# Eight-core streaming encoder step on Trainium2: the first up tile's gate side takes W (inverse · mix) into the same PSUM columns as W x

## The chip, the cores and the metric

The kernel runs as one program on the eight NeuronCores of one Trainium2 chip. Every core computes 128 of the 1,024 prompt frames and one of the eight sample streams, from its own inputs, and no core waits for another. The metric is the device time of the slowest core in microseconds (us). What a measurement of this kernel can tell from no change is about 0.5% of it, 1.9 us.

## The reference, cut to what matters

```python
x = x + rms_norm(mix, norm_g[1])          # mix: output of the three mixers @ w_out

h2 = rms_norm(x, norm_g[2])
gate, val = jnp.split(h2 @ w_up, 2, axis=-1)
gate_c, ffn_conv_new = causal_dwconv(gate, ffn_conv_h, ffn_conv_w, ffn_conv_b)
f = (jax.nn.gelu(gate_c) * val) @ w_down
x = x + rms_norm(f, norm_g[3])
```

`rms_norm(x, g)` is x times the inverse root of the mean of squares of a row, times g. The root belongs to a token, so it can be multiplied in behind a matmul that contracts over channels.

## The kernel before, in words

All operands are fp32 and stand channel-major: 128 channels on the partitions, tokens along the free side. A core holds N = 146 token columns (2 halo frames, 128 own, 16 sample frames), NY = 144 of them without the halo, and KD = 8 channel tiles (k). An fp32 matmul call shows as two MATMUL records in the trace; they are called passes here, so a k tile of one side of an up tile is two passes.

The program is written by hand, engine by engine, and each engine runs its list in the order written. Semaphores are the only order between the engines. Around the change the stages are:

- **mix**. TensorE adds up the output projection of the mixers in three banks (L1583). In between it computes `W x_own_g` for the gate side of the first up tile, from the input x alone (`up_of_input`, L1647), into columns 0 to 145 of bank 4. ScalarE squares the mix (`sq`) and writes `mix_g`, the mix times both gains (L757). A means matrix on TensorE turns the squares into the mean (L1635, L1639), ScalarE takes the root (L746) and VectorE the reciprocal, `inverse0` (L1210).
- **x1_g**. VectorE computes `x1_g = mix_g * inverse0 + x_own_g` in four groups of 1, 2, 3 and 2 channel tiles, two instructions a group (L1237, L1238). The trace calls the tile `x_g`. The second instruction counts up `x1_g_ready`.
- **up(0)**, the first of FT = 24 up tiles. Its gate side was made up of two halves: the `W x` above, and `W mix_g` (L1673), which needs no inverse and stands in columns 290 to 435 of the same bank. VectorE joined them afterwards in `conv0` as `W mix_g * inverse0 + W x` (L1244, L1245). Its value side is `W x1_g` (L1679), k tile by k tile as `x1_g` comes.
- **up(1)**, then the mean of the squares of x1 (L1635), for `inverse1`, then up(2), then down(0) (L1687), and from there up(j) and down(j - 2) in turn to the end. VectorE scales each gate side by `inverse1` (L1254, L1255), convolves it in three instructions (L1256 to L1260), ScalarE takes the gelu (L787), VectorE multiplies (`f`, L1266, L1267), and down(j) waits for that.

Weights come through rings of buffers; SyncE starts a load when the matmuls on the buffer's earlier contents are done.

Of the kernel before, what the change touches and what calls it, by code (L numbers as in the profile page):

```python
# [22 lines left out]
ALU = mybir.AluOpType  # L23
# [6 lines left out]
KD = D // P  # L30
# [3 lines left out]
FH = 2  # L34
# [3 lines left out]
N = T - LO  # L38
NY = OWN + TS
# [60 lines left out]
UP_BANKS = (4, 3, 2)  # L100
# [40 lines left out]
def encoder_step(nc, i, o):  # L141
    with ExitStack() as ctx:
        def sb(name, shape, dt=F32, stack=ctx):
            return stack.enter_context(nc.sbuf_tensor(name, shape, dt))

        def sem(name):
            return ctx.enter_context(nc.semaphore(name))
# [60 lines left out]
        with ExitStack() as s:  # L208
# [9 lines left out]
            with ExitStack() as b:  # L218
                sq = sb("sq", [P, KD, N], F32, b)
                mix_g = sb("mix_g", [P, KD, N], F32, b)  # L220
                x_own_g = sb("x_own_g", [P, KD, N], F32, b)
                tmp = sb("tmp", [P, KD, N], F32, b)
                x1 = sb("x1", [P, KD, N], F32, b)
                x1_g = sb("x1_g", [P, KD, N], F32, b)
                root = sb("root", [P, N], F32, b)
                ssum = sb("ssum", [P, 3, N], F32, b)
                inv = [sb(f"inverse{k}", [P, N], F32, b) for k in range(2)]
                gate_pad = sb("gate_pad", [P, FT, FPAD], F32, b)
                conv = [sb(f"conv{k}", [P, N], F32, b) for k in range(3)]
# [5 lines left out]
        PS = ctx.enter_context(nc.psum_tensor("PS", [P, 8, 512], F32))  # L235
# [44 lines left out]
        ssum_ready, mean_ready, root_ready = sem("ssum_ready"), sem("mean_ready"), sem("root_ready")  # L280
        inverse_ready, y_ready_pool = sem("inverse_ready"), sem("y_ready_pool")
        x1_ready, x1_g_ready, tmp_ready = sem("x1_ready"), sem("x1_g_ready"), sem("tmp_ready")
        mix_g_ready, x_own_g_ready = sem("mix_g_ready"), sem("x_own_g_ready")
        up_done, conv_f_ready = sem("up_done"), sem("conv_f_ready")
        gelu_ready, f_ready = sem("gelu_ready"), sem("f_ready")
# [527 lines left out]
        def _(dve):  # L813
            step = Chain(dve, dve_step)
# [383 lines left out]
            def sum_tiles(k, w):  # L1198

                for b, (d0, n) in enumerate(BANKS3[0:SUMMED[k]]):  # L1200
                    dve.wait_ge(sq_ready, SQ_BEFORE[k] + b + 1)
                    if k >= 1 and b == 0:
                        dve.wait_ge(mean_ready, k)
                    dve.tensor_reduce(ssum[:, b, 0:w], sq[:, d0:d0 + n, 0:w].rearrange("p d c -> p c d"), AX.X, ALU.add)\
                       .then_inc(ssum_ready, 1)

            def invert(k, w):
                dve.wait_ge(root_ready, k + 1)
                dve.reciprocal(inv[k % 2][:, 0:w], root[:, 0:w]).then_inc(inverse_ready, 1)  # L1210
                dve.wait_ge(inverse_ready, k + 1)

            def spread(k, n, w):
                return inv[k % 2][:, 0:w].rearrange("p (a c) -> p a c", a=1).to_broadcast([P, n, w])
# [12 lines left out]
            for d in range(KD):  # L1227
                last = dve.tensor_scalar(x_own_g[:, d, :], x_own[:, d, :], par[:, G0 + 2 * KD + d:G0 + 2 * KD + d + 1], None,
                                         ALU.mult)
# [3 lines left out]
            dve.wait_ge(x_own_g_ready, 1)  # L1233
            for d0, n in ((0, 1), (1, 2), (3, 3), (6, 2)):
                dve.wait_ge(mix_g_ready, d0 + n)
                t = x1_g[:, d0:d0 + n, :]
                step(dve.tensor_tensor(t, mix_g[:, d0:d0 + n, :], spread(0, n, N), ALU.mult))  # L1237
                dve.tensor_tensor(t, t, x_own_g[:, d0:d0 + n, :], ALU.add).then_inc(x1_g_ready, n)  # L1238
            for b, (d0, n) in enumerate(BANKS3):
                normed_plus(0, b, x1[:, d0:d0 + n, :], x_own[:, d0:d0 + n, :]).then_inc(x1_ready, 1)  # L1240
            sum_tiles(1, N)
            dve.wait_ge(up_done, 1)
            ps = PS[:, UP_BANKS[0], :]
            step(dve.tensor_tensor(conv[0][:, :], ps[:, N + NY:2 * N + NY], inv[0][:, :], ALU.mult))  # L1244
            step(dve.tensor_tensor(conv[0][:, :], ps[:, 0:N], conv[0][:, :], ALU.add))  # L1245
            invert(1, N)

            for j in range(FT):
                dve.wait_ge(up_done, j + 1)  # L1250
                ps = PS[:, UP_BANKS[j % 3], :]
                g, c, v = gate_pad[:, j, :], conv[j % 3], val[j % 2]
                gate = c if j == 0 else ps[:, 0:N]
                dve.tensor_tensor(g[:, 0:FH + OWN], gate[:, 0:FH + OWN], inv[1][:, 0:FH + OWN], ALU.mult)  # L1254
                step(dve.tensor_tensor(g[:, FPAD - TS:FPAD], gate[:, FH + OWN:N], inv[1][:, FH + OWN:N], ALU.mult))  # L1255
                step(dve.tensor_scalar(c[:, :], g[:, 0:N], par[:, FCW + j:FCW + j + 1], par[:, FCB + j:FCB + j + 1],  # L1256
                                       ALU.mult, ALU.add))
                step(dve.scalar_tensor_tensor(c[:, :], g[:, 1:1 + N], par[:, FCW + FT + j:FCW + FT + j + 1], c[:, :],
                                              ALU.mult, ALU.add))
                dve.scalar_tensor_tensor(c[:, :], g[:, 2:2 + N], par[:, FCW + 2 * FT + j:FCW + 2 * FT + j + 1], c[:, :],  # L1260
                                         ALU.mult, ALU.add).then_inc(conv_f_ready, 1)
                step(dve.tensor_tensor(v[:, 0:NY], ps[:, N:N + NY], inv[1][:, FH:N], ALU.mult))
                dve.wait_ge(gelu_ready, j + 1)
                if j >= 3:
                    dve.wait_ge(down_done, j - 2)
                dve.tensor_tensor(f[j % 3][:, 0:OWN], c[:, 0:OWN], v[:, 0:OWN], ALU.mult)  # L1266
                dve.tensor_tensor(f[j % 3][:, OWN:NY], c[:, N - TS:N], v[:, OWN:NY], ALU.mult).then_inc(f_ready, 1)  # L1267
# [8 lines left out]
        def _(pe):  # L1276
# [118 lines left out]
            for g in range(2):  # L1395
                n = KD // X_PARTS[g]
# [144 lines left out]
            for n, (kind, j) in enumerate(OUTS):  # L1541
# [11 lines left out]
                elif kind == "bk":  # L1553
                    w = BKW // 2
                    channels(u, j, [(PS[:, b0 + c, 0:w], slice(BK0 + c * w, BK0 + (c + 1) * w)) for c in range(2)], (kind, j))
                elif kind in ("y", "fq", "bq"):
                    raw_arrived(pe, u)
                    w = raw[u % 2][:, 0:UNIT].rearrange("p (k c) -> p k c", k=KD)
                    for t in range(2):
                        for k in range(KD):  # L1560
                            last = pe.matmul(PS[:, b0 + t, 0:N], w[:, k, t * P:(t + 1) * P], h_own[:, k, :],  # L1561
                                             start=k == 0, stop=k == KD - 1)
# [78 lines left out]
            def up_of_input():  # L1641

                pe.wait_ge(direct_loaded[NWO], 16)
                pe.wait_ge(x_own_g_ready, 1)
                w = direct[NWO][:, 0:UNIT].rearrange("p (s k c) -> p s k c", s=2, k=KD)
                for k in range(KD):
                    pe.matmul(PS[:, UP_BANKS[0], 0:N], w[:, 0, k, :], x_own_g[:, k, :], start=k == 0, stop=k == KD - 1,  # L1647
                              skip_group_check=True)

            for d in range(KD):  # L1650
                if d == KD - 1:
                    up_of_input()
                    mean_of_sums(0, N, 2)
                mix_out(d, BY_BAND if d < KD - 1 else BY_LRU + BY_FORGET + BY_BAND)
# [6 lines left out]
            def up(j):  # L1661
                r = NWO + j
                pe.wait_ge(direct_loaded[r % RING], 16 * (r // RING + 1))
                if j == 2:
                    pe.wait_ge(tmp_ready, 3)
                if j >= 3:
                    pe.wait_ge(f_ready, j - 2)
                w = direct[r % RING][:, 0:UNIT].rearrange("p (s k c) -> p s k c", s=2, k=KD)
                ps = PS[:, UP_BANKS[j % 3], :]
                if j == 0:  # L1670
                    for k in range(KD):
                        pe.wait_ge(mix_g_ready, k + 1)
                        pe.matmul(ps[:, N + NY:2 * N + NY], w[:, 0, k, :], mix_g[:, k, :], start=False, stop=k == KD - 1,  # L1673
                                  skip_group_check=True)
                for side, k in [(side, k) for side in range(1 if j == 0 else 0, 2) for k in range(KD)]:
                    if j == 0 and side == 1:
                        pe.wait_ge(x1_g_ready, k + 1)
                    cols = slice(0, N) if side == 0 else slice(FH, N)
                    last = pe.matmul(ps[:, side * N:N + side * NY], w[:, side, k, :], x1_g[:, k, cols],  # L1679
                                     start=j > 0 and side == 0 and k == 0, stop=k == KD - 1, skip_group_check=True)  # L1680
                last.then_inc(up_done, 1)

            def down(j):
# [7 lines left out]
                if j < FT - 1:  # L1691
                    last.then_inc(down_done, 1)

            up(0)
            up(1)
            mean_of_sums(1, N, 3).then_inc(mean_ready, 1)
            for j in range(2, FT):
                up(j)
                down(j - 2)
# [142 lines left out]
```

## Time and profile before

| | |
|---|---|
| time, median of 3 runs (lowest to highest) | 386.19 us (384.61 to 386.72) |
| time of the profiled execution | 387.35 us |
| its span on the slowest core, core 5 | 385.4 us |
| spans of the eight cores | 381.8 to 385.4 us |
| TensorE matmul busy | 364.6 us, 95% of the span |
| VectorE, ScalarE, GpSimd busy | 53%, 38%, 4% of the span |

A matmul record's duration is modelled from its issue to its end; records overlap, and the start-to-start distance is what one pass costs in a row of them.

### The profile page before, as it was taken

The numbers are of one execution on the slowest core, as the hardware profiler recorded it, in microseconds if no ns is written. First come the engines' busy times: TensorE is split into PE (matmuls) and PEld (weight loads), VectorE is DVE, ScalarE is ACT, GpSimd is POOL, SyncE is SP. The second block draws the span as 40 slices with busy tenths as digits, with TensorE's granted clock in tenths as the row PEclk, the third lists the DMA queues.
The fourth block names the chain that finished last, engine by engine and source line by source line (L and its number), as shares of the span: only waits on it lengthen the run. The fifth ranks groups of instructions, "written<-read, shape, count | busy, mean of one in ns | idle before, by whom it ended". The sixth has DMA issues, their size and how long they took to land.

```text
span 385.4 us, 6853 instructions; the slowest of 8 cores (381.8 to 385.4 us)
## 1 busy us (share of the span) xinstructions
PE 364.6 (95%) x2873; PEld 340.0 (88%) x2873; DVE 202.8 (53%) x501; ACT 146.2 (38%) x257; POOL 14.1 (4%) x23
## 2 busy tenths in 40 slices
PE   1999999999999999999999998999999999999991
PEld 1879998997998997598877997999999999999990
DVE  2699779186299267274456229742342432433425
ACT  2496534766952765706465361200000000000032
POOL 0000000000000000001054000000000000000002
PEclk9999999999999999989999999999999999999996
DMA  7993035001220320744299999977878788730001
GB/s 166 292 331 130 2 111 220 0 2 53 78 90 1 111 109 10 234 162 143 58 318 351 305 331 330 334 222 298 263 248 293 253 269 274 253 118 0 2 7 61
DMA packets 14934, 65.82 MB, mean 171 GB/s; under 512 B 1952, under 2 KB 3748, under 8 KB 9784
## 3 DMA queue, kind: packets, MB, share of 16 engines
q1 hardware_dynamic: 14904, 65.38, 51.4%
q8 instruction: 23, 0.38, 0.4%
q14 instruction: 7, 0.06, 0.0%
HBM read 63.88 MB, written 1.50 MB: 170 GB/s over the span
## 4 chain that ended last, share of the span: by engine, by line
PE 85%; DMA 4%; DVE 3%; ACT 2%; issue 2%; SPq 1%; POOL 1%; DVEq 0%; POOLq 0%
PE PS L1679 23%; PE PS L1317 17%; PE PS L1330 13%; PE PS L1687 12%; PE PS L1376 4%; PE PS L1583 4%; PE PS L1561 3%; DMA x_in<-in_x 3%; PE PS L1297 2%; PE PS L1481 2%; DMA mask_x<-in_bmask_x 1%; PE PS L1390 1%; PE PS L1529 1%; DVE inverse L1210 1%; PE PS L1443 1%
## 5 line engine op out<-in xcount | busy, mean ns | idle before, releaser
L1679 PE MATMUL PS<-x_g,direct 128*128 128x144 f32 (+1 forms) x496 | 64.6, 287 | 1.2 <-DVE x_g L1238 1.2
L1679 PEld LDWEIGHTS PS<-x_g,direct 128*128 128x128 f32 x496 | 62.4, 189 | 2.0 <-DVE x_g L1238 2.0
L787 ACT ACTIVATE conv<-conv 128x146 f32<-128x146 f32 x24 | 7.8, 325 | 120.8 <-DVE conv L1260 120.8
L1687 PE MATMUL PS<-f,dn 128*128 128x144 f32 x384 | 50.7, 286 | 0.2 <-DVE f L1267 0.2
L1687 PEld LDWEIGHTS PS<-f,dn 128*128 128x128 f32 x384 | 48.5, 190 | 0.4 <-issue 0.4
L1254 DVE TENSOR_TENSOR gate_pad<-PS,inverse 128x130 f32<-128x130 f32 x23 | 6.7, 293 | 71.8 <-PE PS L1679 71.8
L1679 PE MATMUL PS<-x_g,raw 128*128 128x146 f32 (+1 forms) x256 | 32.9, 286 | 0.0
L1679 PEld LDWEIGHTS PS<-x_g,raw 128*128 128x128 f32 x256 | 32.2, 189 | 0.0
L645 ACT ACTIVATE gate_r<-PS,par 64x348 f32<-64x348 f32 x24 | 13.1, 547 | 30.0 <-PE PS L1297 29.9
L1317 PEld LDWEIGHTS PS<-h_lo,w_hi 128*128 128x128 f32 x128 | 20.9, 188 | 1.6 <-issue 1.6
L1317 PEld LDWEIGHTS PS<-h_hi,w_lo 128*128 128x128 f32 x128 | 20.9, 188 | 1.6 <-issue 1.6
L1317 PE MATMUL PS<-h_lo,w_hi 128*128 128x384 f32 (+1 forms) x128 | 22.3, 328 | 0.0
L1317 PE MATMUL PS<-h_hi,w_lo 128*128 128x384 f32 (+1 forms) x128 | 22.2, 328 | 0.0
L1317 PE MATMUL PS<-h_hi,w_hi 128*128 128x384 f32 (+1 forms) x128 | 22.2, 328 | 0.0
L1317 PEld LDWEIGHTS PS<-h_hi,w_hi 128*128 128x128 f32 x128 | 20.9, 188 | 0.0
L1376 PE MATMUL PS<-h_hi,w_hi 128*128 128x384 f32 (+1 forms) x48 | 11.1, 371 | 10.0 <-ACT h_hi L551 10.0
L1330 PEld LDWEIGHTS PS<-w_hi,h_hi 128*128 128x128 f32 x128 | 16.8, 194 | 2.9 <-issue 2.9
L1330 PE MATMUL PS<-w_hi,h_hi 128*128 128x260 f32 (+1 forms) x128 | 19.1, 293 | 0.0
L1330 PE MATMUL PS<-w_lo,h_hi 128*128 128x260 f32 (+1 forms) x128 | 18.6, 290 | 0.0
L1376 PEld LDWEIGHTS PS<-h_hi,w_hi 128*128 128x128 f32 x48 | 8.3, 211 | 11.4 <-issue 9.7
L1330 PE MATMUL PS<-w_hi,h_lo 128*128 128x260 f32 (+1 forms) x128 | 18.0, 283 | 0.0
L1330 PEld LDWEIGHTS PS<-w_lo,h_hi 128*128 128x128 f32 x128 | 17.1, 197 | 0.0
(222 smaller groups left out, 572.0 us busy)
## 6 DMA issues: line engine op xcount, KB each, us to landing
direct<-in_wup SPq DMA_DIRECT2D x16, 1024.0 KB, 6.8
dn<-in_wdn SPq DMA_DIRECT2D x24, 512.0 KB, 6.1
raw<-in_win SPq DMA_DIRECT2D x8, 1024.0 KB, 6.3
raw<-in_wup SPq DMA_DIRECT2D x8, 1024.0 KB, 6.8
raw<-in_wo SPq DMA_DIRECT2D x2, 1024.0 KB, 8.2
cum_all<-cum_dram SPq DMA_DIRECT2D x2, 1024.0 KB, 8.1
direct<-in_wo SPq DMA_DIRECT2D x2, 1024.0 KB, 13.2
x_in<-in_x SPq DMA_DIRECT2D x4, 384.0 KB, 9.4
```

The costliest lines, as they stand in the source:

```text
L645: last = act.activation(dst[rows, cols], PS[src, bank, 0:LC], ACT.Sigmoid, bias=par[rows, bias + j:bias + j + 1])
L787: act.activation(conv[j % 3][:, :], conv[j % 3][:, :], ACT.Gelu_apprx_tanh).then_inc(gelu_ready, 1)
L1254: dve.tensor_tensor(g[:, 0:FH + OWN], gate[:, 0:FH + OWN], inv[1][:, 0:FH + OWN], ALU.mult)
L1297: last = pe.matmul(PS[out, bank, 0:LC], gate_w[lower, gate, j, lower], xconvs[j % 2][lower, LC * c:LC * (c + 1)], start=True, stop=True)
L1317: last = pe.matmul(out, weight(u, wp)[:, k, t * P:(t + 1) * P], halves[ap][:, k, cols], start=(m == 0 and k == 0), stop=(m == 2 and k == K ...
L1330: last = pe.matmul(out, halves[ap][:, k, cols], weight(u, wp)[:, k, 0:width], start=(m == 0 and k == 0), stop=(m == 2 and k == KD - 1))
L1376: last = pe.matmul(PS[:, 3 * t + g, 0:w], weight(0, wp)[:, k, t * P:(t + 1) * P], halves[ap][:, k, c0:c0 + w], start=(m, k) == (0, 0), sto ...
L1481: last = pe.matmul(flat[rows, cols], lhs, rhs, start=start, stop=stop, skip_group_check=True)
L1561: last = pe.matmul(PS[:, b0 + t, 0:N], w[:, k, t * P:(t + 1) * P], h_own[:, k, :], start=k == 0, stop=k == KD - 1)
L1583: last = pe.matmul(mixed_of(d), w[:, k, (d % 2) * P:(d % 2 + 1) * P], mix[:, k, :], start=(d % 3 == 0 or d == KD - 1) and k == BY_LRU[0], ...
L1679: last = pe.matmul(ps[:, side * N:N + side * NY], w[:, side, k, :], x1_g[:, k, cols], start=j > 0 and side == 0 and k == 0, stop=k == KD - ...
L1687: last = pe.matmul(down_of(d), dn[j % DOWN_RING][:, d * P:(d + 1) * P], f[j % 3][:, :], start=j == 0 and d % 3 == 0, stop=j == FT - 1, ski ...
```

## The change

The separate product `W mix_g` and VectorE's two joining instructions go. VectorE's first instruction of a group now writes `mix_g * inverse0` back into `mix_g` and counts up a new semaphore, `mix_scaled_ready`; the second adds `x_own_g` as before. TensorE adds `W (inverse0 · mix)` onto the open accumulation of `W x` (columns 0 to 145), k tile by k tile, in turn with the value side of the same k tile. The number of matmuls is the same, and `gate` of tile 0 is now read from PSUM like that of every other tile.

```diff
--- before.py
+++ after.py
@@ -280,6 +280,7 @@
         ssum_ready, mean_ready, root_ready = sem("ssum_ready"), sem("mean_ready"), sem("root_ready")
         inverse_ready, y_ready_pool = sem("inverse_ready"), sem("y_ready_pool")
         x1_ready, x1_g_ready, tmp_ready = sem("x1_ready"), sem("x1_g_ready"), sem("tmp_ready")
+        mix_scaled_ready = sem("mix_scaled_ready")
         mix_g_ready, x_own_g_ready = sem("mix_g_ready"), sem("x_own_g_ready")
         up_done, conv_f_ready = sem("up_done"), sem("conv_f_ready")
         gelu_ready, f_ready = sem("gelu_ready"), sem("f_ready")
@@ -1233,16 +1234,13 @@
             dve.wait_ge(x_own_g_ready, 1)
             for d0, n in ((0, 1), (1, 2), (3, 3), (6, 2)):
                 dve.wait_ge(mix_g_ready, d0 + n)
-                t = x1_g[:, d0:d0 + n, :]
-                step(dve.tensor_tensor(t, mix_g[:, d0:d0 + n, :], spread(0, n, N), ALU.mult))
-                dve.tensor_tensor(t, t, x_own_g[:, d0:d0 + n, :], ALU.add).then_inc(x1_g_ready, n)
+                m = mix_g[:, d0:d0 + n, :]
+                dve.tensor_tensor(m, m, spread(0, n, N), ALU.mult).then_inc(mix_scaled_ready, n)
+                dve.wait_ge(mix_scaled_ready, d0 + n)
+                dve.tensor_tensor(x1_g[:, d0:d0 + n, :], m, x_own_g[:, d0:d0 + n, :], ALU.add).then_inc(x1_g_ready, n)
             for b, (d0, n) in enumerate(BANKS3):
                 normed_plus(0, b, x1[:, d0:d0 + n, :], x_own[:, d0:d0 + n, :]).then_inc(x1_ready, 1)
             sum_tiles(1, N)
-            dve.wait_ge(up_done, 1)
-            ps = PS[:, UP_BANKS[0], :]
-            step(dve.tensor_tensor(conv[0][:, :], ps[:, N + NY:2 * N + NY], inv[0][:, :], ALU.mult))
-            step(dve.tensor_tensor(conv[0][:, :], ps[:, 0:N], conv[0][:, :], ALU.add))
             invert(1, N)
 
 
@@ -1250,7 +1248,7 @@
                 dve.wait_ge(up_done, j + 1)
                 ps = PS[:, UP_BANKS[j % 3], :]
                 g, c, v = gate_pad[:, j, :], conv[j % 3], val[j % 2]
-                gate = c if j == 0 else ps[:, 0:N]
+                gate = ps[:, 0:N]
                 dve.tensor_tensor(g[:, 0:FH + OWN], gate[:, 0:FH + OWN], inv[1][:, 0:FH + OWN], ALU.mult)
                 step(dve.tensor_tensor(g[:, FPAD - TS:FPAD], gate[:, FH + OWN:N], inv[1][:, FH + OWN:N], ALU.mult))
                 step(dve.tensor_scalar(c[:, :], g[:, 0:N], par[:, FCW + j:FCW + j + 1], par[:, FCB + j:FCB + j + 1],
@@ -1644,7 +1642,7 @@
                 pe.wait_ge(x_own_g_ready, 1)
                 w = direct[NWO][:, 0:UNIT].rearrange("p (s k c) -> p s k c", s=2, k=KD)
                 for k in range(KD):
-                    pe.matmul(PS[:, UP_BANKS[0], 0:N], w[:, 0, k, :], x_own_g[:, k, :], start=k == 0, stop=k == KD - 1,
+                    pe.matmul(PS[:, UP_BANKS[0], 0:N], w[:, 0, k, :], x_own_g[:, k, :], start=k == 0, stop=False,
                               skip_group_check=True)
 
             for d in range(KD):
@@ -1669,15 +1667,16 @@
                 ps = PS[:, UP_BANKS[j % 3], :]
                 if j == 0:
                     for k in range(KD):
-                        pe.wait_ge(mix_g_ready, k + 1)
-                        pe.matmul(ps[:, N + NY:2 * N + NY], w[:, 0, k, :], mix_g[:, k, :], start=False, stop=k == KD - 1,
+                        pe.wait_ge(mix_scaled_ready, k + 1)
+                        pe.matmul(ps[:, 0:N], w[:, 0, k, :], mix_g[:, k, :], start=False, stop=k == KD - 1,
                                   skip_group_check=True)
-                for side, k in [(side, k) for side in range(1 if j == 0 else 0, 2) for k in range(KD)]:
-                    if j == 0 and side == 1:
                         pe.wait_ge(x1_g_ready, k + 1)
+                        last = pe.matmul(ps[:, N:N + NY], w[:, 1, k, :], x1_g[:, k, FH:N], start=False, stop=k == KD - 1,
+                                         skip_group_check=True)
+                for side, k in [(side, k) for side in range(2 if j > 0 else 0) for k in range(KD)]:
                     cols = slice(0, N) if side == 0 else slice(FH, N)
                     last = pe.matmul(ps[:, side * N:N + side * NY], w[:, side, k, :], x1_g[:, k, cols],
-                                     start=j > 0 and side == 0 and k == 0, stop=k == KD - 1, skip_group_check=True)
+                                     start=side == 0 and k == 0, stop=k == KD - 1, skip_group_check=True)
                 last.then_inc(up_done, 1)
 
             def down(j):
```

On TensorE, at up(0). Before, the eight calls on `mix_g` stand ahead of the eight on `x1_g` (`x_g`), behind the two of the mean of squares:

```order
L1639 MATMUL PS<-sq,cst 128x146 [waits sq_ready] x2
L1673 MATMUL PS<-mix_g,direct 128x146 [waits mix_g_ready,direct_loaded4]
L1673 MATMUL PS<-mix_g,direct 128x146 [waits mix_g_ready] x7
L1679 MATMUL PS<-x_g,direct 128x144 [waits x1_g_ready] x8
L1679 MATMUL PS<-x_g,direct 128x146 [waits direct_loaded5]
```

The same place in the changed kernel, whose line numbers are a little lower:

```order
L1637 MATMUL PS<-sq,cst 128x146 [waits sq_ready] x2
L1671 MATMUL PS<-mix_g,direct 128x146 [waits mix_scaled_ready,direct_loaded4]
L1674 MATMUL PS<-x_g,direct 128x144 [waits x1_g_ready]
L1671 MATMUL PS<-mix_g,direct 128x146 [waits mix_scaled_ready]
L1674 MATMUL PS<-x_g,direct 128x144 [waits x1_g_ready]
```

The pair goes on for all eight k tiles. The calls on `mix_g` wait for VectorE's scaled product now, where they waited for ScalarE's unscaled one, and each stands just ahead of the value side of its k tile.

On VectorE, between the sums of squares of x1 and the first gate tile, before:

```order
L1204 TENSOR_REDUCE ssum<-sq 128x146 [waits sq_ready] x2
L1244 TENSOR_TENSOR conv<-PS,inverse 128x146 [waits up_done]
L1245 TENSOR_TENSOR conv<-PS,conv 128x146 [waits dve_step]
L1210 RECIPROCAL inverse<-root 128x146 [waits root_ready,dve_step]
L1254 TENSOR_TENSOR gate_pad<-conv,inverse 128x130 [waits up_done,inverse_ready]
```

And in the changed kernel:

```order
L1205 TENSOR_REDUCE ssum<-sq 128x146 [waits sq_ready] x2
L1211 RECIPROCAL inverse<-root 128x146 [waits root_ready]
L1252 TENSOR_TENSOR gate_pad<-PS,inverse 128x130 [waits up_done,inverse_ready]
L1253 TENSOR_TENSOR gate_pad<-PS,inverse 128x16
L1254 TENSOR_SCALAR conv<-gate_pad,par 128x146 [waits dve_step]
```

The two joining instructions ahead of the reciprocal are gone, and nothing else in VectorE's order moved.

## Rows read from the trace of the kernel before

**Rows 1.** Cores: span and mean granted TensorE clock, three of the eight.

```profile
core 1: 384.6 us, clock 0.988
...
core 2: 382.4 us, clock 0.992
...
core 5: 385.4 us, clock 0.988
```

**Rows 2.** Timeline of TensorE, core 5: start, length, line, tiles, records [idle before].

```profile
228.94 1.06 PE L1639 MATMUL PS<-sq,cst 128*128 128x146 f32 x4
229.84 2.16 PE L1673 MATMUL PS<-mix_g,direct 128*128 128x146 f32 x16
232.27 0.51 PE L1679 MATMUL PS<-x_g,direct 128*128 128x144 f32 x2 [0.27 <-DVE x_g L1238]
233.21 0.76 PE L1679 MATMUL PS<-x_g,direct 128*128 128x144 f32 x4 [0.43 <-DVE x_g L1238]
234.45 5.65 PE L1679 MATMUL PS<-x_g,direct 128*128 128x144 f32 x42 [0.48 <-DVE x_g L1238]
239.94 0.91 PE L1635 MATMUL PS<-ssum,cst 128*128 128x146 f32 x6
```

**Rows 3.** Timeline of VectorE, core 5, the same stretch.

```profile
230.46 1.07 DVE L1210 RECIPROCAL inverse<-root 128x146 f32<-128x146 f32 x1 [4.45 <-ACT root L746]
231.56 0.31 DVE L1237 TENSOR_TENSOR x_g<-mix_g,inverse 128x146 f32<-128x146 f32 x1
231.90 0.31 DVE L1238 TENSOR_TENSOR x_g<-x_g,x_own_g 128x146 f32<-128x146 f32 x1
232.13 0.46 DVE L1237 TENSOR_TENSOR x_g<-mix_g,inverse 128x292 f32<-128x292 f32 x1
232.69 0.46 DVE L1238 TENSOR_TENSOR x_g<-x_g,x_own_g 128x292 f32<-128x292 f32 x1
233.07 0.61 DVE L1237 TENSOR_TENSOR x_g<-mix_g,inverse 128x438 f32<-128x438 f32 x1
233.78 0.62 DVE L1238 TENSOR_TENSOR x_g<-x_g,x_own_g 128x438 f32<-128x438 f32 x1
...
234.87 0.46 DVE L1238 TENSOR_TENSOR x_g<-x_g,x_own_g 128x292 f32<-128x292 f32 x1
...
239.96 0.30 DVE L1244 TENSOR_TENSOR conv<-PS,inverse 128x146 f32<-128x146 f32 x1
240.29 0.31 DVE L1245 TENSOR_TENSOR conv<-PS,conv 128x146 f32<-128x146 f32 x1
```

**Rows 4.** Chain that ended last, core 5: start, us, what.

```profile
240.89 0.39 ACT root L746
...
245.05 2.20 PE PS L1687 x16
```

**Rows 5.** Waits of TensorE from 245 us to the end: us, times, longest.

```profile
PE PS L1635 <- DVE ssum L1204: 0.5, 1, 0.5
PE PS L1687 <- DVE f L1267: 0.2, 1, 0.2
```

**Rows 6.** Busy time by stretch, core 5: PE, PEld, DVE, ACT, POOL, clock, DMA.

```profile
162.00:164.00 2.00, 2.00 (x9) 0.76 (x9) 1.97 (x2) 0.00 (x0) 0.00 (x0) 1.00 0.93 295
164.00:166.00 2.00, 2.00 (x11) 2.00 (x12) 1.90 (x6) 0.00 (x0) 0.00 (x0) 0.54 0.89 377
166.00:168.00 2.00, 2.00 (x13) 2.00 (x13) 2.00 (x1) 0.00 (x0) 0.00 (x0) 0.60 0.04 16
...
375.00:380.00 5.00, 1.86 (x11) 1.21 (x10) 3.10 (x5) 2.96 (x10) 0.96 (x1) 0.92 0.00 0
```

**Rows 7.** Timeline of TensorE, core 5: passes of 256 columns.

```profile
165.48 1.91 PE L1330 MATMUL PS<-w_lo,h_hi 128*128 128x256 f32 x8
...
169.26 1.11 PE L1330 MATMUL PS<-w_lo,h_hi 128*128 128x256 f32 x8
```

**Rows 8.** Busy time by stretch, core 5, the stage of the change.

```profile
229.00:240.00 11.00, 9.68 (x70) 8.66 (x70) 9.06 (x19) 3.08 (x8) 0.00 (x0) 1.00 1.01 334
```

## The prediction, made before the changed kernel had run

> **What bounds the kernel now.** I read the cores first, then the chain of waits, then the timelines of the stage that the change touches. TensorE is busy for 364.6 of 385.4 us. From 245 us to the end it waits for another engine for 0.7 us in all [rows 5], so after that point the kernel is TensorE's list run off without holes, and whatever delays its start there delays the end by as much. The reader should see that the change lives just ahead of that stretch, from 229 to 245 us, in the one place where TensorE does wait: for VectorE.
>
> The timeline of TensorE [rows 2] has this order: the last mean of squares ends at 230.00 (228.94 + 1.06), the 16 passes of `W mix_g` run from 229.84 to 232.00, and then come three short holes of 0.27, 0.43 and 0.48 us, in which it waits for `x1_g`. Beside it VectorE [rows 3] has the reciprocal from 230.46 to 231.53 and then the four groups. So `W mix_g` runs while the inverse is being made. Its 2 us cost nothing before: they lie in a hole that TensorE would have had anyway.
>
> **The change on TensorE: a cover is taken away.** The gate products now need the scaled mix. VectorE's first instruction of the first group starts at 231.56 and takes 0.31, so the first gate pass can start at 231.87, plus 0.05 of signal (x1_g ready at 232.21, its first pass at 232.27): 231.92. From 230.00 to 231.92 TensorE has nothing to do, a hole of 1.92 us that is new. The number of passes is the same, so the 16 gate passes now stand among the 16 value passes.
>
> Prices: one pass in a row costs 0.123 us (16 passes of `W mix_g`: (2.16 - 0.29) / 15 = 0.125, and the 42 at 234.45 the same once a hole of 0.2 in them is taken out), a k tile of one side 0.246. A start after a hole costs 0.10 more: two passes take 0.51 where 0.29 + 0.12 = 0.41 would do, four take 0.76 instead of 0.66 [rows 2].
>
> VectorE's own times stay: the same eight instructions of the same shapes, one writes in place. I cost that at nothing, since L1238 already wrote in place over `x_g` at the speed of L1237 beside it (0.46 and 0.46) [rows 3]. The signals are then: scaled mix of k 0 at 231.87, k 1 and 2 at 232.59, k 3 to 5 at 233.68, k 6 and 7 before 234.87; x1_g at 232.21, 233.15, 234.40, 235.33. Following TensorE through them:
> - gate 0 from 231.92, value 0 from 232.27, gate 1 from 232.64: single pairs, each with a hole before it.
> - value 1 from 233.20, then gate 2, value 2, gate 3 without a hole, 0.10 + 4 x 0.246 = 1.08, done by 234.29 and so inside the old wait.
> - value 3 cannot start before x1_g at 234.45, just as now. From here nine k tiles are left (value 3 to 7 and gate 4 to 7), all ready in time: 0.10 + 9 x 0.246 = 2.31, up(1) starts at 236.76.
>
> Before, five k tiles were left at 234.45, with the wait for k 6 and 7 between them: 0.10 + 5 x 0.246 = 1.33, and x1_g of k 6 at 235.39 against 235.29 where its first pass would have been, which with its own 0.10 of start makes a hole of 0.20; up(1) started at about 235.98. Four gate tiles more, 0.98, less the hole of 0.20 that they fill: **+0.78 us**. Check: 42 passes and three means later L1635 starts at 239.94 [rows 2], and 239.94 - 32 x 0.1235 = 235.99.
>
> That 0.78 goes straight on. The mean of squares of x1, the root at 240.89 and the whole chain to `f` follow TensorE's L1635, and down(0) starts at 245.05 behind `f` [rows 4]. VectorE's sums for it are ready in time, so everything after up(1) moves by 0.78.
>
> **The change on VectorE: two instructions gone.** L1244 and L1245 took 0.30 and 0.31, from 239.96 to 240.60 [rows 3]. The reciprocal behind them waits for the root, which ScalarE starts at 240.89 [rows 4], so they ended 0.3 us ahead of even its start. They were hidden: worth 0. The first gate tile reading PSUM instead of `conv0` is worth under 0.01 (the other gate tiles take 0.29 for what took 0.30 here). No DMA is added or moved; ring loads start behind up tiles, which move together with what needs them, and TensorE waits for no load after 245 us [rows 5].
>
> **The clock.** This is the second term, and the larger one. Over 229 to 240 us the granted clock is 1.00 [rows 8]. It falls to 0.50 in two places of this trace. At the end it falls during 375 to 380 us (0.92 over that stretch), in which TensorE had 11 records and 1.86 of 5.00 us busy, with holes between them. And on core 5 it falls at about 164 us, where the stretch before shows 2.00 of 2.00 us busy, but with nine records and weight loads of only 0.76 us; 164 to 166 has 0.54 and 166 to 168 has 0.60 [rows 6]. That makes (1 - 0.54) x 2 / 0.5 + (1 - 0.60) x 2 / 0.5 = 3.4 us at half clock, after which it is 1.00 again. In that time passes of 256 columns took 1.91 us for eight where later eight took 1.11 [rows 7], from start to start about 0.21 against 0.12. By that ratio, 1.8 to 2, a pass of 0.123 becomes 0.22 to 0.246; I take the upper one. Cores 1 and 5 have such a mean clock, 0.988, and spans of 384.6 and 385.4; core 2, at 0.992, has 382.4 [rows 1]: an early fall marks the slowest cores.
>
> After the change TensorE does this between the last L1639 pass and 233.2: a hole of 1.92 us and three lonely pairs. That is as thin as the tail in which the clock fell; before, the 16 passes of `W mix_g` lay here. I expect the clock to fall once here on most cores, late in the thin part or just behind it, between 232.4 and 233.6, as the two falls in rows 6 came behind thin work, and to stay down for 3.4 us. Bounds of the cost: nothing, if it falls so early that the low stretch ends with the waits; and if all 3.4 us lie over dense work, 3.4 / 0.246 = 14 passes with 0.12 us more each, **1.7 us**. Following core 5 with 0.246 a pass from 232.4 to 235.8: gate 1 from 232.64 (0.20 to start), its and value 1's passes end at 233.8, then gate 2, value 2, gate 3, value 3 by 235.8, and the eight tiles left at full clock take 1.97, to 237.8 instead of 236.8: 1.0. A fall at 233.6 gives 1.4 the same way. I take 1.1: the slowest cores count, and 1.0 is core 5's.
>
> The Trainium skill ("TensorE: Matmul & The Clock Gate", The HAM clock gate) has the clock fall back after TensorE has been idle for a while, and throttled operation cost its kernels much where every tile waited for a long DMA. Passes spread through this stage break up its idle time, so by that rule it would keep its clock and the sum would end at +0.78. The row at 162 us, fully busy ahead of a fall, does not agree with it, so here the measurement weighs more.
>
> **Sum.** 387.35 is the profiled execution's time; 0.78 + 0 + 1.1 gives 389.2 for it. It lies 1.2 us over the median of the runs, 386.19, and I add the same to the median: 386.2 + 1.9 = **388.1 us**, 0.49% over it. About 0.5% (1.9 us) is what a measurement here can tell from no change, so the forecast itself lies on that edge.
>
> **Rivals.**
> - The clock does not fall. Then only the lost cover counts: 386.2 + 0.78 = 387.0. For it: the clock did hold over three holes here before. Against it: the rows at 162 and 375 us. Chance 0.17; the skill's rule above is its reason.
> - Slower, beyond doubt: the clock falls where work is dense, from about 234.3 on, so that all 14 passes pay, 0.78 + 1.7 = 2.5: 388.7; or the slowest core gets it twice. It decides from a fall later than 233.8. Chance 0.09.
> - Faster: VectorE's two instructions are on the path after all. It would need the root to come before they end. They are 0.6 us, but TensorE itself waits only 0.2 for `f` [rows 5], so it gains at most 0.2, and only if the gate passes cost nothing: 386.0. To show as faster it would also need luck with the clock's early fall at 164 us, absent in more runs than before (384.6 was the lowest of three). Chance 0.04.
> - The forecast, lost cover and one fall: 0.70, with a range of its own of 387.2 to 388.9.
>
> **How the numbers follow.** The 0.70 splits around 388.1: 0.35 above it, 0.35 below. Slower by over 0.5% is 0.35 + 0.09 = 0.44; within it 0.35 + 0.17 + 0.01 = 0.53; faster 0.03. For 8 in 10, the range reaches down through the first rival to 386.4 (387.0 less 0.6 for executions without the early fall) and up to 389.2 (388.7 plus 0.5 for the other bound of the start of the fall).
>
> **What would show it.** The chain up to 231.5 unchanged; TensorE idle for about 1.9 us up to the first gate pass; no L1244 and L1245 and a reciprocal that still waits for the root; up(1) at least 0.78 later, measured from the reciprocal; and in the stretch from 232 to 237 us a granted clock well under 1.00 on most cores, with 0.25 us from pass to pass. If the clock stays 1.00 there, my second term is wrong. If up(1) starts less than 0.7 later with the clock at 1.00, the first is. If down(0) does not move with L1635, something else was binding it.

## The result and the profile after

The ratio of the changed kernel to the one before is **1.0046, interval 1.0027 to 1.0064**; the forecast was 388.1 / 386.19 = 1.0049. Eight of the 14 executions of the changed kernel ran in a slower state of the chip, at 411.6 to 414.8 us, and are left out; the other six took 386.08 to 388.61 us (median 387.6). So the change makes the kernel about 1.8 us slower, an effect at the edge of what can be told from none.

The profiled execution took 386.93 us, its slowest core is core 3. TensorE around up(0) there (start, length, line, tiles, records, idle before), which answers to [rows 2]:

```profile
226.68 1.06 PE L1637 MATMUL PS<-sq,cst 128*128 128x146 f32 x4
229.75 0.49 PE L1671 MATMUL PS<-mix_g,direct 128*128 128x146 f32 x2 [2.01 <-DVE mix_g L1238]
230.07 0.44 PE L1674 MATMUL PS<-x_g,direct 128*128 128x144 f32 x2
230.38 0.71 PE L1671 MATMUL PS<-mix_g,direct 128*128 128x146 f32 x2
...
232.07 0.68 PE L1674 MATMUL PS<-x_g,direct 128*128 128x144 f32 x2
232.55 0.69 PE L1671 MATMUL PS<-mix_g,direct 128*128 128x146 f32 x2
...
235.23 0.41 PE L1671 MATMUL PS<-mix_g,direct 128*128 128x146 f32 x2
235.47 0.41 PE L1674 MATMUL PS<-x_g,direct 128*128 128x144 f32 x2
235.72 4.12 PE L1678 MATMUL PS<-x_g,direct 128*128 128x146 f32 x32
239.67 0.91 PE L1633 MATMUL PS<-ssum,cst 128*128 128x146 f32 x6
```

The reader should see three things: the new hole of 2.01 us; in the middle one side of a k tile every 0.48 us (232.07 to 232.55); and at the end one every 0.24 (235.23 to 235.47). Busy time by stretch of the same core (length, PE, PEld, DVE, ACT, POOL, granted clock, DMA), where [rows 8] had 1.00 throughout:

```profile
226.60:229.70 3.10, 1.00 (x6) 0.56 (x5) 1.44 (x3) 1.50 (x5) 0.00 (x0) 1.00 0.96 328
229.70:231.70 2.00, 1.95 (x9) 1.70 (x10) 1.79 (x5) 0.00 (x0) 0.00 (x0) 0.72 1.02 348
231.70:233.70 2.00, 2.00 (x10) 2.00 (x9) 1.86 (x5) 0.00 (x0) 0.00 (x0) 0.50 1.11 352
233.70:235.70 2.00, 2.00 (x17) 2.00 (x16) 1.97 (x4) 0.81 (x2) 0.00 (x0) 0.93 0.91 274
```

Core 6 is the one core of the eight on which the clock stayed at 1.00 in this stage, a comparison that the trace itself supplies. Its TensorE:

```profile
226.01 1.06 PE L1637 MATMUL PS<-sq,cst 128*128 128x146 f32 x4
229.08 0.49 PE L1671 MATMUL PS<-mix_g,direct 128*128 128x146 f32 x2 [2.01 <-DVE mix_g L1238]
...
233.84 4.12 PE L1678 MATMUL PS<-x_g,direct 128*128 128x146 f32 x32
237.80 0.91 PE L1633 MATMUL PS<-ssum,cst 128*128 128x146 f32 x6
```

From the first pass of the mean of squares to the second mean of sums it takes 237.80 - 226.01 = 11.79 us here; before, 239.94 - 228.94 = 11.00 [rows 2], on all eight cores. That is the lost cover: 0.79. The other seven cores take 12.69 to 13.20: the clock's fall, 0.9 to 1.4 more.

### The profile page after: what moved, and what is told of

Read it like the earlier page. It is cut to its first block, busy times and chain, and to the rows that moved or that the text cites. A ratio compares the mean times of both kernels' runs of the same rounds, so it can differ in the third digit from the quotient of the medians.

```text
span 385.1 us, 6853 instructions; the slowest of 8 cores (383.2 to 385.1 us)
## 1 busy us (share of the span) xinstructions
PE 365.0 (95%) x2873; PEld 340.6 (88%) x2873; DVE 203.8 (53%) x499; ACT 146.3 (38%) x257; POOL 13.4 (3%) x23
## 4 chain that ended last, share of the span: by engine, by line
PE 91%; DVE 2%; DMA 2%; ACT 2%; SPq 2%; issue 0%; DVEq 0%
PE PS L1678 23%; PE PS L1315 17%; PE PS L1328 13%; PE PS L1686 12%; PE PS L1581 5%; PE PS L1374 4%; PE PS L1559 3%; PE PS L1295 2%; PE PS L1479 2%; DMA x_in<-in_x 2%; PE PS L1441 2%; PE PS L1527 1%; PE PS L1497 1%; PE PS L1388 1%; SPq L369 1%; DVE inverse L1211 1%
## 5 line engine op out<-in xcount | busy, mean ns | idle before, releaser
L1678 PE MATMUL PS<-x_g,direct 128*128 128x146 f32 (+1 forms) x480 | 61.7, 286 | 0.0
L1678 PEld LDWEIGHTS PS<-x_g,direct 128*128 128x128 f32 x480 | 60.3, 189 | 0.0
```

## The experiments

A core's early part varies, by up to 3.6 us between the cores of the kernel before (its first pass of the mean of squares starts at 225.34 to 228.94 us), most of it on cores with the clock's other fall, at 162 to 165 us; so whole spans compare badly. The table has distances on TensorE that have this out: **A**, from the first pass of the mean of squares to up(1); **B**, from the last 28 mix passes to the second mean of sums. Both repeat within 0.02 us over cores wherever the clock stays up.

| kernel | A, us | B, us | clock falls here on | ratio to before (interval) |
|---|---|---|---|---|
| before | 7.04 | 16.98 | no core | |
| changed | 7.83; 8.74 to 9.25 | 17.77; 18.67 to 19.18 | 7 of 8 | 1.0046 (1.0027 to 1.0064) |
| e1_filler | 7.83 | 17.77 | none | 1.0025 (1.0013 to 1.0036) |
| e2_no_mix | 7.74 to 8.07 | 17.67 to 19.24 | 8 of 8 | 1.0048 (1.0029 to 1.0067) |
| e3_moved | 7.74 | 15.93 | none | 0.9985 (0.9970 to 0.9999) |
| e4_spread | 7.00 | 15.18 | none | 0.9946 (0.9926 to 0.9965) |
| e5_joins | 7.83; 8.76 to 9.24 | 17.77; 18.70 to 19.18 | 6 of 8 | a single execution, 387.37 us |
| e6_group | 7.36; 8.77 to 9.00 | 17.30; 18.70 to 18.94 | 7 of 8 | 1.0043 (1.0026 to 1.0059) |
| e7_group_moved | 7.28 | 15.46 | none | 0.9957 (0.9943 to 0.9971) |
| e8_best | 6.68 | 14.62 | none | 0.9928 (0.9916 to 0.9940) |
| e9_both | 6.96 | 14.91 | none | 0.9946 (0.9933 to 0.9959) |

**e1_filler: the hole filled with work that nobody needs.**

```diff
                 if j == 0:
+                    for k in range(KD):
+                        pe.matmul(ps[:, N + NY:2 * N + NY], w[:, 0, k, :], x_own_g[:, k, :], start=False, ...)
                     for k in range(KD):
                         pe.wait_ge(mix_scaled_ready, k + 1)
```

> The changed kernel with 16 passes of W x_own_g added in TensorE's hole ahead of the first gate product (into columns 290 to 435 of the bank, read by nobody). Theory (lost cover 0.78 us plus one fall of the clock, 0.9 to 1.4 us): the filler costs nothing by itself, the clock stays at 1.00 over the stage on every core, the distance from the last L1637-type passes (mean of squares) to up(1) is 7.8 us on all cores as on core 6 of the changed kernel, where seven others had 8.7 to 9.25; time 0.3 to 0.4% below the changed kernel, ratio to before 1.001 to 1.003. Rival (the order of the passes or the in-place write costs the time, the clock is a by-product): distance stays near 9 us, ratio 1.0045 or more.

TensorE of core 5 in this kernel, by start and length:

```profile
227.20 1.06 PE L1637 MATMUL PS<-sq,cst 128*128 128x146 f32 x4
228.10 2.16 PE L1670 MATMUL PS<-x_own_g,direct 128*128 128x146 f32 x16
230.18 0.52 PE L1674 MATMUL PS<-mix_g,direct 128*128 128x146 f32 x2
...
235.03 1.16 PE L1681 MATMUL PS<-x_g,direct 128*128 128x146 f32 x8
```

The busy time of the same core over the second half of the former hole and the passes behind it, columns as above:

```profile
229.00:231.00 2.00, 2.00 (x16) 1.73 (x14) 1.83 (x5) 0.50 (x2) 0.00 (x0) 1.00 1.07 352
```

A is 7.83 on every core (235.03 - 227.20 here), and the clock stays at 1.00. Sixteen useless passes shorten this stage by 0.9 to 1.4 us on the seven cores that had the fall. The ratio goes the same way, from 1.0046 to 1.0025, by less than the 0.3 to 0.4% that I expected, and the two intervals overlap a little; the distances are the firm evidence. What is left is the cover alone: 0.79 / 385.4 = 0.2%. The rival is out: order and in-place write are as in the changed kernel, and A is not near 9.

**e2_no_mix: the cover taken from the kernel before, no pass added.** This kernel leaves the mix out of the gate side of tile 0.

```diff
-                    for k in range(KD):
-                        pe.wait_ge(mix_g_ready, k + 1)
-                        pe.matmul(ps[:, N + NY:2 * N + NY], w[:, 0, k, :], mix_g[:, k, :], start=False, ...)
+                    pe.wait_ge(mix_g_ready, KD)
```

> The kernel before without the 16 passes of W mix_g (the gate side of tile 0 then lacks the mix; VectorE still reads the columns). No pass is added anywhere; only the cover goes and a hole of about 2.2 us stands in its place. If passes alone counted, the time would be that of before (ratio 1.000) or less. Theory: the clock falls behind the hole on most cores and costs 0.7 to 1.3 us by itself, distance from the mean of squares to up(1) 7.8 to 8.3 us against 7.05 before, ratio 1.002 to 1.0035. Rival (a thin stretch does not bring the clock down, it was the extra passes behind it): clock 1.00, distance 7.05, ratio 1.000.

TensorE of core 1 in this kernel:

```profile
225.66 1.06 PE L1639 MATMUL PS<-sq,cst 128*128 128x146 f32 x4
229.08 0.48 PE L1676 MATMUL PS<-x_g,direct 128*128 128x144 f32 x2 [2.36 <-DVE x_g L1238]
229.93 9.16 PE L1676 MATMUL PS<-x_g,direct 128*128 128x144 f32 x46 [0.36 <-DVE x_g L1238]
238.92 0.91 PE L1635 MATMUL PS<-ssum,cst 128*128 128x146 f32 x6
```

And its busy time by stretch, the granted clock last but two:

```profile
229.40:232.80 3.40, 3.04 (x13) 2.61 (x12) 3.15 (x7) 0.00 (x0) 0.00 (x0) 0.51 1.00 323
232.80:236.00 3.20, 3.20 (x15) 3.20 (x15) 3.13 (x7) 1.59 (x3) 0.00 (x0) 0.50 1.00 343
```

Sixteen passes fewer, and the kernel is slower by 0.5%, above what I expected. On cores 1, 6 and 7 the clock stays down into up(1), about twice as long as elsewhere. From the first pass of the mean of squares to the second mean of sums the eight cores take 11.69 to 13.26 us (238.92 - 225.66 here) against 11.00. Work that lies in a hole is worth more than nothing.

**e3_moved: the hole filled with needed work.** The `W x_own_g` passes stood ahead of the last mix tile, on the path to the mean.

```diff
             for d in range(KD):
-                if d == KD - 1:
-                    up_of_input()
-                    mean_of_sums(0, N, 2)
                 mix_out(d, ...)
+            mean_of_sums(0, N, 2)
 ...
             mean_of_squares(0, N, 7).then_inc(mean_ready, 1)
+            up_of_input()
```

> The changed kernel with the 16 passes of W x_own_g moved from ahead of the last mix tile into the hole ahead of the first scaled product, and the two means of sums moved behind the last mix tile. Theory: the mean of squares comes up to 1.97 us earlier (ScalarE, free at 227.4 on core 5 of before, may hold it back by 0.3 to 0.4), the hole is filled with work that was needed anyway, the clock stays at 1.00, and the lost cover of 0.78 remains: net -1.6 + 0.8 = -0.8 to -1.2 us against before, ratio 0.997 to 0.998. Rival (the place of W x_own_g mattered because ScalarE and VectorE need its time): the mean does not come earlier and the ratio is 1.002 or more.

B is 1.05 us shorter than before and the clock holds on all cores. 1.05 us less would be a ratio of 0.9973; it came out at 0.9985, above my range, with 0.9973 inside its interval.

**e4_spread: the same in the kernel before, into every hole.** Each entry below names a value tile and the k tiles of `W x_own_g` that go ahead of it.

```diff
+            INPUT_BEFORE = {0: (1, 2), 1: (2, 4), 3: (4, 8)}
 ...
                     if j == 0 and side == 1:
+                        if k in INPUT_BEFORE:
+                            input_tiles(*INPUT_BEFORE[k])
                         pe.wait_ge(x1_g_ready, k + 1)
```

> The kernel before (separate W mix product, two joining instructions on VectorE) with W x_own_g moved too: k tile 0 ahead of W mix, k tile 1 ahead of the first value tile, 2 and 3 ahead of the second, 4 to 7 ahead of the fourth, where TensorE waits for x1_g. Theory: all three holes and the cover are full, no pass waits but for the last x1_g, clock 1.00, the mean comes 1.6 us earlier and nothing is given back: -1.5 to -1.9 us, ratio 0.995 to 0.996, so the old structure beats the new one in the same place by 0.8 us. Rival (VectorE's joins become the bound once TensorE is not): reciprocal of the second norm waits for them and the gain is under 1.2 us.

TensorE of core 0:

```profile
224.44 0.41 PE L1650 MATMUL PS<-x_own_g,direct 128*128 128x146 f32 x2
224.69 2.16 PE L1676 MATMUL PS<-mix_g,direct 128*128 128x146 f32 x16
226.68 0.41 PE L1650 MATMUL PS<-x_own_g,direct 128*128 128x146 f32 x2
226.93 0.45 PE L1684 MATMUL PS<-x_g,direct 128*128 128x144 f32 x2
227.22 0.66 PE L1650 MATMUL PS<-x_own_g,direct 128*128 128x146 f32 x4
227.81 0.76 PE L1684 MATMUL PS<-x_g,direct 128*128 128x144 f32 x4
228.40 1.16 PE L1650 MATMUL PS<-x_own_g,direct 128*128 128x146 f32 x8
```

There is no idle time in brackets left. B is 1.80 us shorter than before, and the ratio is 0.9946. The old structure with its cover is 0.75 us better than the new one in e3_moved (15.18 against 15.93), though the two runs also differ in where the moved passes stand.

**e5_joins: the two joining instructions put back into the changed kernel.**

```diff
             sum_tiles(1, N)
+            dve.wait_ge(up_done, 1)
+            ps = PS[:, UP_BANKS[0], :]
+            step(dve.tensor_tensor(conv[0][:, :], ps[:, 0:N], inv[0][:, :], ALU.mult))
+            step(dve.tensor_tensor(conv[0][:, :], ps[:, 0:N], conv[0][:, :], ALU.add))
             invert(1, N)
```

> The changed kernel with the two joining instructions of VectorE put back at their place as idle work (they read the finished gate columns and write conv0, which is overwritten before it is read). Theory (they were hidden): up(1) and the second mean of sums stand where they stand in the changed kernel for the same clock; from that mean to down(0) it takes 5.03 us in the changed kernel and 5.11 in the one before on every core, and the 0.08 comes back because the reciprocal waits for two semaphores again: 5.11. Rival (the 0.08 comes from the first gate tile reading PSUM): 5.03.

The chain that ended last, in the changed kernel, from root to reciprocal:

```profile
240.62 0.39 ACT root L747
241.01 0.02 issue
241.04 1.08 DVE inverse L1211
```

The same piece of the chain in e5_joins:

```profile
240.98 0.39 ACT root L747
241.38 0.03 issue
241.40 0.02 DVEq L1210
241.43 0.04 issue
241.47 1.08 DVE inverse L1211
```

From the second mean of sums to down(0) it takes 5.10 us again (5.03 in the changed kernel). The two instructions themselves are hidden, as forecast; what they cost was the second semaphore that the reciprocal waited for. e8_best below bears this out: it keeps both instructions, takes the semaphore away, and has 5.03.

**e6_group and e7_group_moved: gate and value tiles in VectorE's groups, not k tile by k tile**, without and with `W x_own_g` in the hole. The edit, shortened:

```diff
-                    for k in range(KD):
-                        (gate k, value k)
+                    for d0, n in ((0, 1), (1, 2), (3, 3), (6, 2)):
+                        for k in range(d0, d0 + n): (gate k)
+                        for k in range(d0, d0 + n): (value k)
```

> The changed kernel with the passes of up(0) ordered by VectorE's groups of 1, 2, 3 and 2 k tiles: all gate tiles of a group, then all its value tiles, in place of k tile by k tile. The waits for x1_g of the second and fourth group then have gate work in front of them. Theory: after the last long wait seven k tiles are left where nine were, so from the mean of squares to up(1) 7.3 to 7.4 us at full clock instead of 7.83; the hole of 1.9 us stays, so the clock still falls on most cores (8.2 to 8.8). Ratio 1.001 to 1.003. Rival (the order within up(0) does not matter, since TensorE is the bound): 7.83 and 1.0045.

> Both: order by groups, and W x_own_g in the hole. Theory: 7.2 to 7.3 us from the mean of squares to up(1) with the clock at 1.00 on all cores, and the mean as early as in the run with W x_own_g moved alone, so 0.45 us better than that one: ratio 0.996 to 0.9975 (that run: 0.9985, interval 0.997 to 0.9999).

On the one core where the clock held, A is 7.36: the order wins 0.47 of the 0.79. Where it fell, A is up to 9.00, so the fall costs 1.4 to 1.6 here and not 0.9 to 1.4. A likely reason, not tested by itself, is that this order has fewer waits in which slower passes cost nothing. The time did not improve: 1.0043, where I expected at most 1.003, and A above the 8.2 to 8.8 that I expected. With the hole filled the same 0.47 arrives in full: B 15.46 against 15.93. The ratio, 0.9957, is a little better than my range; its interval just touches that of e3_moved.

**e8_best: e4_spread, with ScalarE's scaling of `tmp` 3 to 5 behind the root, and one semaphore less ahead of the reciprocal.** The edit, shortened:

```diff
-                for d in range(d0, d0 + n):
-                    last = times_g(1, d, tmp[:, d, :], mixed_of(d))
+                if d0 == 0:
+                    (as before; for tiles 3 to 5 the same behind norm_root and mix_scaled(7, 1))
 ...
-            step(dve.tensor_tensor(conv[0][:, :], ps[:, 0:N], conv[0][:, :], ALU.add))
+            dve.tensor_tensor(conv[0][:, :], ps[:, 0:N], conv[0][:, :], ALU.add).then_inc(joined, 1)
             invert(1, N)
+            dve.wait_ge(joined, 1)
 ...
-                dve.wait_ge(up_done, j + 1)
+                if j > 0:
+                    dve.wait_ge(up_done, j + 1)
```

> The spread version of the kernel before, with two more edits: ScalarE scales tmp of tiles 3 to 5 after the root in place of ahead of the last squares, and VectorE's second reciprocal waits for the root alone (the join is waited for one instruction later). Theory: the last squares come 0.5 to 0.6 us earlier, since ScalarE and no longer TensorE set them, and the reciprocal 0.07: another 0.6 us, -2.4 to -2.6 us against before, ratio 0.993 to 0.994. Rival (tmp comes too late for VectorE): the waits for tmp take the place and nothing is won over 0.9946.

ScalarE of core 0; the last two squares have only one scaling (`mix_g`) between them, and the root follows:

```profile
222.41 0.37 ACT L770 ACTIVATE sq<-PS 128x146 f32<-128x146 f32 x1
222.58 0.47 ACT L757 ACTIVATE mix_g<-PS,stat 128x146 f32<-128x146 f32 x1
223.12 0.29 ACT L770 ACTIVATE sq<-PS 128x146 f32<-128x146 f32 x1
224.11 0.38 ACT L746 ACTIVATE root<-PS,stat 128x146 f32<-128x146 f32 x1 [0.71 <-PE PS L1645]
```

B is another 0.56 shorter, 5.03 us from the second mean of sums to down(0), and the ratio 0.9928, just better than my range: 2.8 us under the kernel before.

**e9_both: the changed kernel with all of it.**

> The changed kernel's way of adding W (inverse mix) in PSUM, with everything the other runs found: order by groups, W x_own_g in the hole, ScalarE's tmp of tiles 3 to 5 behind the root. Against the best version of the old way it differs only in the cover: 5.85 us from the reciprocal to up(1) where that has 5.57. Theory: 1.11 us from the mean of squares to the reciprocal as there, 0.28 us more behind it, clock 1.00 over the stage on all cores: ratio 0.9935 to 0.9945, at most 0.3 us behind the best version of the old way (0.9928). Rival (the saved VectorE instructions pay once TensorE is no longer late): ratio 0.9925 or less.

B is 14.91 against 14.62, the 0.29 of cover that the group order does not win back. The ratio, 0.9946, is a little above my range; its interval overlaps that of e8_best. No run here shows an advantage of adding in PSUM.

## Where the prediction was right, and where it missed

- **The cover.** "+0.78" for four more k tiles behind the last wait, less the hole that they fill: measured 7.83 - 7.04 = 0.79 on core 6 and on all eight cores of e1_filler. The hole came out at 2.01 against 1.92: the first gate pass of core 3 starts 0.15 behind the scaled mix (229.60 to 229.75), where I had put 0.05. It cost nothing, since the last wait, for `x1_g` of k tile 3, came where I had it.
- **The clock.** I expected one fall on most cores, late in the thin part or just behind it, that is 3.5 to 4.7 us after the first pass of the mean of squares (232.4 and 233.6 less 228.94), at 1.0 to 1.4 us. It fell on 7 of 8 cores, 3.0 to 4.7 us after that pass, and cost 0.9 to 1.4, more the later it came. On cores 2 and 5 it came sooner than I had allowed, about where the first gate pass starts: on core 2 TensorE is idle from 227.5 to 228.4, and the granted clock is 0.50 from 228.4 to 231.8. My doubling of a pass to 0.246 us at half clock shows as (232.55 - 232.07) / 2 = 0.24. e1_filler takes the fall away and leaves the cover, e2_no_mix takes the cover away without adding a pass and brings the fall.
- **The total.** Both terms are borne out by the distances. That the ratio agrees to 0.0003, with an interval of about 0.0019 to each side, is in part luck.
- **VectorE's two instructions at 0.** This step missed by a little: they are hidden, but down(0) came 0.07 to 0.08 earlier relative to the mean. I had read that they ended before the root, and not that their step semaphore stayed in the reciprocal's wait, as VectorE's order ahead of the prediction shows (`root_ready,dve_step`). The row between the root and the reciprocal would have told its price.
- **In place, DMA.** Nothing showed: the eight group instructions take 0.31, 0.46, 0.61 us as in [rows 3], and TensorE waits 0.7 us for other engines behind 245 us, as in [rows 5].
- **The first rival.** With no fall of the clock the time would have been 387.0; the clock fell on seven cores of eight. The Trainium skill ("TensorE: Matmul & The Clock Gate", The HAM clock gate) has the clock fall back after TensorE has been idle for a while, which I took to leave it up where passes are spread through the stage. The traces do not bear this reading out: a hole of 2.01 us with single pairs of passes behind it was followed by the fall. The measurement decides.
- **The slower rival.** A fall that begins only over dense work, 4.9 us or more after the first pass of the mean of squares (233.8 - 228.94), came on no core of the changed kernel. The dearer falls of the other runs had other forms: in e6_group a fall 3.1 to 4.7 us after that pass cost 1.4 to 1.6, and in e2_no_mix a low stretch of double length cost 1.9 to 2.3 on three cores, counted against the 11.00 of the kernel before. That is nearer to the rival's other form, a core that gets the fall twice.

## What to carry to other kernels

Work in a hole of the bounding engine is not free to remove. Price it twice: what it costs where it goes, and what the hole does to the granted clock; if a hole must stay, look first for needed work on the path ahead of it that can move in, as `W x_own_g` could here. Order a bounding engine's passes by the groups in which its operand arrives, so that what is ready stands ahead of what is still waited for. A gain in order can vanish under a fallen clock, so fix the hole first.

## What the runs showed of the hardware that I had not expected

- TensorE's granted clock fell from 2.4 to 1.2 GHz behind a hole of 2.0 to 2.4 us with lone pairs of passes after it on 28 of 32 cores (changed kernel 7 of 8, e2_no_mix 8, e5_joins 6, e6_group 7). It stayed up on 8 of 8 cores in each of the six kernels in which the hole was filled, with useless passes (e1_filler) or with needed ones (e3_moved, e4_spread, e7_group_moved, e8_best, e9_both). The lone pairs are there in e1_filler too, so they do not bring the fall by themselves; whether the hole does without them, and why four cores were spared, stays open.
- In e2_no_mix the granted clock of core 1 was 0.51 over the 6.9 us from 229.4 to 236.3, with dense work in the second half of it, and cores 6 and 7 had such a stretch too (6.8 and 6.9 us). What makes it twice as long as on the other five cores stays open.
- A VectorE instruction that waits for two semaphores, the one for a late ScalarE result, started 0.10 us after that result (240.98 + 0.39 to 241.47 in e5_joins); with one semaphore 0.03 (240.62 + 0.39 to 241.04 in the changed kernel).
